# Unused products and another order of scatter and loads in the last expert step

**Profile.** How to read it: one execution, slowest core, us unless ns; L and a number is a source line. 1 busy time by engine, 2 the same in 40 slices (tenths; PEclk the granted TensorE clock), 3 DMA queues, 4 the chain that set the end, 5 groups by cost and what they waited for, 6 DMA issues and landing times.

```text
span 464.6 us, 7760 instructions
## 1 busy us (share of the span) xinstructions
PE 440.6 (95%) x3042; PEld 316.7 (68%) x3042; DVE 269.2 (58%) x525; ACT 187.5 (40%) x354; POOL 38.2 (8%) x35
## 2 busy tenths in 40 slices
PE   8999999999999999999999999999998999948984
PEld 7999899899999999998776354363543544613232
DVE  3759667899999987866567452522546416112023
ACT  6653557545654636564474041140131121300124
POOL 1010000213212331410000000000000000000000
PEclk9999999999999999999999999999999999969989
DMA  9993556878844467766199999999999999999992
GB/s 273 290 294 93 182 158 213 283 255 293 281 148 140 143 198 262 286 246 195 26 419 423 409 416 394 413 415 394 423 421 422 420 421 419 423 421 420 419 355 93
DMA packets 57143, 141.68 MB, mean 305 GB/s; under 512 B 8747, under 2 KB 40722, under 8 KB 45842
## 3 DMA queue, kind: packets, MB, share of 16 engines
q1 hardware_dynamic: 56818, 141.10, 80.6%
q10 hardware_dynamic: 288, 0.07, 0.1%
HBM read 140.11 MB, written 1.05 MB: 304 GB/s over the span
## 4 chain that ended last, share of the span: by engine, by line
PE 78%; DMA 13%; SPq 4%; DVE 2%; ACT 1%; issue 1%; ACTq 0%; DVEq 0%
PE bank L2070 14%; PE bank L1699 12%; PE bank L1701 11%; PE bank L1700 11%; PE bank L2115 7%; DMA expert_slots<-in_w_exp_down 6%; DMA scratch<-in_w_exp_up 5%; SPq L540 4%; PE bank L1676 2%; PE bank L1930 2%; PE bank L2190 2%; PE bank L1932 2%; PE bank L1931 2%; PE bank L2011 1%; PE bank L2191 1%; DMA expert_slots<-in_w_in 1%
## 5 line engine op out<-in xcount | busy, mean ns | idle before, releaser
L1699 PE MATMUL bank<-act_hi,w_parts 128*128 128x256 f32 x384 | 110.0, 286 | 0.6 <-DVE w_parts L1044 0.5
L1701 PE MATMUL bank<-act_lo,w_parts 128*128 128x256 f32 x384 | 107.9, 281 | 0.0
L1700 PE MATMUL bank<-act_hi,w_parts 128*128 128x256 f32 x384 | 107.8, 281 | 0.0
L1044 DVE TENSOR_TENSOR w_parts<-expert_slots,w_parts 128x1024 fp32r<-128x1024 f32 (+4 forms) x63 | 80.1, 1299 | 17.8 <-ACT w_parts L720 17.7
L2070 PE MATMUL bank<-expert_slots,merged_t 128*64 128x512 f32 (+1 forms) x304 | 81.4, 605 | 7.5 <-DMA part_words<-in_w_exp_up 6.6
L1699 PEld LDWEIGHTS bank<-act_hi,w_parts 128*128 128x128 f32 x384 | 72.8, 189 | 2.9 <-issue 1.6
L1700 PEld LDWEIGHTS bank<-act_hi,w_parts 128*128 128x128 f32 x384 | 72.4, 189 | 0.1
L1701 PEld LDWEIGHTS bank<-act_lo,w_parts 128*128 128x128 f32 x384 | 72.4, 189 | 0.0
L720 ACT ACTIVATE w_parts<-expert_slots 128x1024 fp32r<-128x1024 f32 (+4 forms) x63 | 62.0, 1021 | 25.3 <-issue 13.2
L2070 PE MATMUL bank<-scratch,merged_t 128*32 128x512 f32 (+1 forms) x112 | 52.6, 622 | 0.0
L2070 PEld LDWEIGHTS bank<-expert_slots,merged_t 128*64 128x64 f32 (+1 forms) x304 | 23.4, 125 | 41.7 <-issue 41.3
(11 more groups left out here) (321 smaller groups left out, 746.2 us busy)
## 6 DMA issues: line engine op xcount, KB each, us to landing
expert_slots<-in_w_exp_gate SPq DMA_DIRECT2D x18, 1024.0 KB, 13.2
expert_slots<-in_w_exp_up SPq DMA_DIRECT2D x18, 1024.0 KB, 15.2
expert_slots<-in_w_exp_down SPq DMA_DIRECT2D x18, 1024.0 KB, 21.3
expert_slots<-in_w_gate SPq DMA_DIRECT2D x16, 1024.0 KB, 5.9
expert_slots<-in_w_in SPq DMA_DIRECT2D x7, 1024.0 KB, 5.7
scratch<-in_w_exp_gate SPq DMA_DIRECT2D x7, 1024.0 KB, 23.3
scratch<-in_w_exp_up SPq DMA_DIRECT2D x7, 1024.0 KB, 25.3
part_words<-in_w_exp_gate SPq DMA_DIRECT2D x6, 1024.0 KB, 20.7
```

What stands on the lines that cost most here:

```text
L1044: ins = V.tensor_tensor(part_slice(WL, q, where), raw, f32(part_slice(WH, q, where)), ALU.subtract)
L1699: mm(dst, wh, xh, start=first, stop=False)
L1700: mm(dst, wl, xh, start=False, stop=False)
L1701: return mm(dst, wh, xl, start=False, stop=last)
```

**Old kernel.**

| what | us |
|---|---|
| median of 3 runs | 466.51 (466.34 to 467.76) |
| the profiled execution's own time | 466.39 |
| its span in the profile | 464.6 |
| TensorE busy | 440.6 (95%) |
| VectorE busy | 269.2 (58%) |
| ScalarE busy | 187.5 (40%) |

**Task.**

```python
def ffn(args):
    xb, e = args
    return (jax.nn.silu(xb @ w1[e]) * (xb @ w3[e])) @ w2[e]
...
y = out[dest] * sw[:, None].astype(out.dtype)
return jax.ops.segment_sum(y, st, num_segments=t)
...
h = h + hierarchical_moe(hn, ...)
return rmsnorm(h, final_g)
```

**Change tried.** After the last group's hidden products, three unused products of 512 columns are made before the transposes, and two more behind them, before the first group's down products. The wait for the final scale moves ahead of them, since they write the bank that it was read from. The first group's scatter moves ahead of the last group's left-half products; two more unused products take its old place, between those products and the adding of their results. Two of the last group's four down weights are now loaded whole, and only the last two as halves, and the waits follow.

```diff
-        HALVED = range(LAST - 4, LAST)
+        HALVED = range(LAST - 2, LAST)
...
                 hidden(n, 1)
+                pe.wait_ge(s.final_g_ready, 2)
+                keep_awake(1, 3)
                 hidden_t(n, 1)
-                pe.wait_ge(s.final_g_ready, 2)
+                keep_awake(1, 2)
                 down(n, 0, 0)
                 down(n, 0, 1)
 
                 pe.wait_ge(s.hidt_sb, n * 2 + 2)
                 keep_awake(0, 1)
+                scatter(n, 0)
+                for position, _, _ in tiles(n, 1)[:-len(HALVED)]:
+                    arrived(position, 2)
                 pe.wait_ge(s.last_first_half, 16 * len(HALVED))
                 last_product(HIDDEN[:, :], slice(0, 512), 0)
                 last_product(HIDDEN[:, :], slice(0, 512), 1).then_inc(s.y_ps, 1)
-                scatter(n, 0)
+                keep_awake(1, 2)
                 pe.wait_ge(s.y_split, n * 4 + 3)
...
-                for position, _, _ in tiles(n, 1)[:-1]:
+                for position, _, _ in tiles(n, 1)[-len(HALVED):-1]:
                     arrived(position, 2)
                 pe.wait_ge(s.last_quarter, 16)
```

**Forecast.** TensorE's in-order work was taken to set the end. Terms of -1.7, +1.3 to 1.8, +1.1 to 1.5, +1.8 to 2.1 and up to +0.2 gave 2.5 to 3.9 us slower; low end taken: 468.8 us, range 467.7 to 470.2.

**Effect.** Slower: a run takes 0.54% more time than it did.

| | us |
|---|---|
| before, median of 8 runs | 466.42 (465.69 to 467.76) |
| after, median of 8 runs | 469.12 (468.28 to 470.06) |
| ratio after to before | 1.0054 (95% interval 1.0039 to 1.007) |
| the profiled execution's own time, after | 470.06, span 468.2 |

The change makes the kernel slower by 0.54%, some 2.5 us (the medians differ by 2.7 us). The profiled span grew by 3.6 us (468.2 against 464.6). Of this 1.1 us was there before the changed part began: ScalarE first reads the last hidden values at 441.75 us instead of 440.64. In the other profiles this point lies anywhere between 440.14 and 441.67, also where all code before it is the same, and in the three profiled variants of the changed kernel at 440.15, 440.24 and 441.06, so these 1.1 us cannot be put down to the change.

The account below looks back on a forecast made before the run.

Parts of the forecast that it names:

- The scatter's move: Before the adds: the scatter no longer covers ScalarE (0.69 us) and VectorE (0.75) bringing the left half out, some 1.6 us.
- The two late unused products: Between left-half products and adds, in the scatter's old place: 1.8 to 2.1 us, all on the path.
- The scatter's wait for the first group's results: Scatter ahead of the left-half products: it may wait up to 0.2 us for the second down's results.
- The unused products ahead of the downs: Around the transposes: three exceed 1.41 us idle by 1.3 to 1.8 us, two exceed 0.66 by 1.1 to 1.5.
- the low end of the sum: Whole step: 2.5 of 2.5 to 3.9 us slower, taken since fillers in a row may cost less than one.
- The strongest other way: Fillers ahead of downs cost some 0.45 us each and fit the idle times; unchanged at 466.5 us; chance within 0.3%: 0.15.
- The clock in the downs: First group's downs: unused products keep the upper clock, 3.40 us at 0.50 become 1.70, taking 1.7 us off the path.
- The loads: Last group's down weights: whole loads may land a little earlier, but no wait for them stands in the chain; buys nothing.

**Why the prediction was right, and where its terms were off.**

The forecast was 468.8 us, slower; it came to 469.12 us against 466.42 before (ratio 1.0054, 1.0039 to 1.007). The main cause is the place of the first group's scatter. With that move alone the kernel took 468.45 us against 466.53 (ratio 1.0044, 1.0025 to 1.0062).

**The scatter's move: right, and the largest part.** The prediction said that the scatter had covered the time in which ScalarE and VectorE bring the left-half products out (0.69 and 0.75 us), and that nothing useful covers it in the new order. With the move alone TensorE stood idle 1.59 us before the adds, where it had gone from the scatter straight into them. The two late unused products, forecast at 1.8 to 2.1 us, took 1.91 us in that place; but they are not the cause. Without them the kernel took 469.49 us, as slow as with them, since the same time is then spent waiting. The scatter's wait for the first group's results, put at up to 0.2 us, added 0.08 net: unused product and scatter together took 3.20 us against 3.12.

**The unused products ahead of the downs: somewhat too dear in the forecast.** Priced from a single one at 1.06 us, they were to cost 2.4 to 3.3 us beyond the idle time that they fill. In a row they took 0.86 us each after the first (three in 2.77 us, two in 1.72); with the transposes 4.72 us stand where 2.58 did, 2.1 us more. That is why the low end of the sum, 2.5 us, was the right one to take; the forecast added 2.3 us, a little less than its own low end. The strongest other way, an unchanged time because such products cost only 0.45 us each, falls with the 0.86 us.

**The clock in the downs: the size right, its standing wrong.** The forecast took 1.7 us off: the first group's down products had run at a granted clock of 0.50, the 1.2 GHz level, and the unused products ahead of them were to keep it up. In the changed kernel they do run at 1.00, the 2.4 GHz level, in 3.61 us instead of 5.28. But the loss was no fixed property of the kernel before. In three profiles of it the clock over most of the downs was 0.50, 0.53 and 1.00, with idle times of about 1.4 and 0.7 to 1.0 us ahead of them; in eight profiled executions without unused products ahead of the downs four were near 0.50 and four at 1.00, and in all six with them, five or three small ones, the clock was 1.00. The Trainium skill, "TensorE: Matmul & The Clock Gate", section "Part 1: The HAM clock gate", says of the start of a kernel that the number of slow products differs from run to run; these traces show the like behind a gap inside a kernel, 3.64 us of downs in one execution and 5.30 in another. And where the clock did hold, the left-half products of the kernel before waited 0.61 us for their loads, so that the step, from ScalarE's reading of the last hidden values to its reading of the last products, was shorter by 0.7 to 1.0 us (14.48 against 15.18 and 15.47), not by 1.7. As far as these profiles go, only executions that would have had the low clock can gain by the unused products, and in the kernel before a part of that goes into the wait for the loads. That the one profile which was priced had the low clock and still stood at the median (466.39 us) was luck: from the third one the same working would have had no 1.7 us to take off. As they cost 2.1 us and win back at most 1.7, the five products alone bring nothing (466.72 us, ratio 1.0000, 0.9989 to 1.0011), and taking them out of the changed kernel gains nothing either (469.10 us).

**The loads: right for the changed kernel, wrong as it was argued.** The prediction said that loading two of the last four down weights whole buys nothing, as no wait for the last loads stood in the chain. It did not ask what the new order of landing would do to the left halves. Made alone, two whole loads ahead of the left halves let the left-half products wait 2.96 us in the profile and made the kernel slower, 467.69 us (ratio 1.0024, 1.0012 to 1.0035). In the changed kernel this cannot be seen, as its left-half products start about 1.0 us after the moment at which those loads had let them go; with four halves put back it took 469.16 us.

The sum in the profiles: 2.14 for the products in the gaps, -1.67 for the downs, 1.91 for the late products, 0.08 for the scatter's own wait, 2.46 us together; the step grew from 15.18 to 17.67 us, by 2.49. The parts alone, by their ratios (the five products ahead of the downs 0, the whole loads 0.24%, the scatter 0.44%), come to 0.68% where the whole is 0.54%; the intervals do not part these two, but the profile shows the loads' wait gone behind the scatter's.

What decides in a given execution whether the clock falls in the gap was not settled. Nor was it tried to have the left halves land earlier, which is what the kernels with four halves and downs at a clock of 1.00 then wait for, 0.52 to 0.61 us in five profiles.

**What to carry to other kernels.**

Before moving independent work forward on an in-order engine, look at what it stands between: here a scatter of 2 us hid the 1.5 us of evacuation between a product and its consumer, and moving it cost all of that. Fit unused products to the idle time that is there, and ask what the next wait leaves of the gain. Five, at 4.49 us in some 2.1 us of idle time, gave back what they cost. Three small ones, one of 512 and two of 256 columns (1.56 us for two and 0.60 us for one in their rows), gave 0.9986 (0.9971 to 1.0001) of the time before, not clear of no gain, and 0.9975 (0.9962 to 0.9988) together with half of the scatter on each side of the left-half products; half of the scatter on each side alone gave 0.9998 (0.9984 to 1.0012). And a granted clock read from one profile is one draw; take a second profile of the unchanged kernel before counting on it.

**What was not expected of the hardware.**

TensorE's clock after the same two idle times, 1.4 and 1.0 us with the transposes between them, was 0.53 in one execution of the kernel before and 1.00 in another (downs of 5.30 and 3.64 us). An idle time of 1.59 us with nothing in it, between the left-half products and their adds, was followed by a clock of 1.00 in both profiles that had it (the scatter moved alone, and the change without its late products), while behind the idle time of 2.96 us for the loads a stretch of 3 us ran at 0.50.
